# A new order of stages in a hybrid attention and convolution layer: norms woven into projections, attention inside the GLU stage

**Profiler page.** One profiled execution on the slowest core, in us unless ns is written; L12 is line 12 of the kernel. 1 busy time (PEld: TensorE's weight loads), 2 busy tenths in 40 slices (PEclk: granted clock), 3 DMA queues, 4 the chain that ended last, 5 costly groups with the idle time before them and its releaser, 6 DMA issues.

```text
span 1211.1 us, 18845 instructions; the slowest of 8 cores (1197.1 to 1211.1 us)
## 1 busy us (share of the span) xinstructions
PE 1086.6 (90%) x7496; PEld 594.8 (49%) x7496; DVE 482.5 (40%) x946; ACT 387.0 (32%) x633; POOL 99.0 (8%) x164
## 2 busy tenths in 40 slices
PE   1499999999999988899916999999999999888995
PEld 1366565344644456344415666554464444654442
DVE  3612212453323446355556111216442144553554
ACT  4623323460212256111146223324412122741111
POOL 0000000000300034000000000000021000530000
PEclk9999999999999999999956999999999999989998
DMA  9947664352856059656597357662635440994443
GB/s 247 213 78 135 115 123 77 81 110 35 112 79 86 3 94 157 134 196 215 186 250 161 60 118 136 112 126 47 113 55 86 70 70 1 147 194 116 173 151 127
DMA packets 87094, 145.05 MB, mean 120 GB/s; under 512 B 5728, under 2 KB 71264, under 8 KB 79584
## 3 DMA queue, kind: packets, MB, share of 16 engines
q0 software_dynamic: 66080, 65.01, 37.9%
q1 hardware_dynamic: 20928, 78.84, 19.6%
HBM read 174.79 MB, written 16.78 MB: 158 GB/s over the span
## 4 chain that ended last, share of the span: by engine, by line
PE 81%; DMA 7%; SPq 3%; DVE 3%; ACT 2%; issue 2%; another core or an unknown queue 0%; POOL 0%; POOLq 0%; ACTq 0%; DVEq 0%
PE bank L948 19%; PE bank L593 9%; PE bank L770 9%; PE bank L808 9%; PE bank L515 8%; PE bank L521 7%; PE bank L563 5%; PE bank L682 5%; DMA arena<-x_ext 4%; SPq L151 3%; PE bank L738 3%; PE bank L856 2%; PE bank L850 2%; DMA arena<-arena 2%; PE bank L873 1%
## 5 line engine op out<-in xcount | busy, mean ns | idle before, releaser
L948 PE MATMUL bank<-arena 128*128 128x512 bf16 x1024 | 225.2, 383 | 6.4 <-DMA arena<-w_out 5.1
L948 PEld LDWEIGHTS bank<-arena 128*128 128x128 bf16 x1024 | 100.8, 99 | 130.3 <-issue 12.4
L515 PE MATMUL bank<-arena 128*128 128x352 bf16 x768 | 126.5, 319 | 2.7 <-DVE arena L435 2.7
L521 PE MATMUL bank<-arena 128*128 128x352 bf16 x768 | 122.5, 313 | 0.0
L808 PE MATMUL bank<-arena 128*128 128x512 bf16 x512 | 115.4, 379 | 0.0
L593 PE MATMUL bank<-arena 128*128 128x512 bf16 x512 | 112.7, 383 | 1.6 <-DVE arena L634 1.6
L770 PE MATMUL bank<-arena 128*128 128x512 bf16 x512 | 112.5, 383 | 0.0
L534 DVE TENSOR_TENSOR arena<-arena 128x352 bf16<-128x352 f32 x48 | 25.2, 526 | 206.9 <-ACT arena L531 206.9
L416 PE MATMUL bank<-arena 128*128 128x128 bf16 x288 | 33.6, 310 | 74.6 <-DVE arena L407 63.8
L515 PEld LDWEIGHTS bank<-arena 128*128 128x128 bf16 x768 | 75.3, 99 | 48.8 <-issue 8.3
L958 ACT ACTIVATE arena<-arena 128x2048 bf16<-128x2048 f32 x16 | 30.6, 1912 | 208.3 <-DVE arena L952 208.3
(11 more groups left out here) (96 smaller groups left out, 1246.6 us busy)
## 6 DMA issues: line engine op xcount, KB each, us to landing
arena<-w_in POOLq DMA_DIRECT2D x20, 2048.0 KB, 19.6
arena<-x_ext SPq DMA_DIRECT2D x34, 1024.0 KB, 11.9
arena<-w_out POOLq DMA_DIRECT2D x8, 2048.0 KB, 41.3
out<-arena SPq DMA_DIRECT2D x16, 1024.0 KB, 3.9
arena<-arena SPq DMA_DIRECT2D x64, 66.0 KB, 4.0
arena<-arena SPq DMA_DIRECT2D x64, 65.9 KB, 3.7
arena<-arena SPq DMA_DIRECT2D x64, 65.9 KB, 3.8
arena<-arena SPq DMA_DIRECT2D x64, 65.8 KB, 4.0
```

The lines of the kernel that those rows point to most:

```text
L515: cx.op('pe', lambda e, k=k, bv=bv, st=st, n=n: e.matmul(out=bank[bv][:, 0:n], lhsT=wbuf.ap[:, k, cc * 256:cc * 256 + 128], rhs=xT.ap[:, k ...
L521: cx.op('pe', lambda e, k=k, bg=bg, st=st, n=n: e.matmul(out=bank[bg][:, 0:n], lhsT=wbuf.ap[:, k, cc * 256 + 128:cc * 256 + 256], rhs=xT.a ...
L948: cx.op('pe', lambda e, k=k, by=by, j=j, woc=wo_ch[nb]: e.matmul(out=bank[by], lhsT=mixT.ap[:, k, j * 128:(j + 1) * 128], rhs=woc.ap[:, k, ...
```

**Old kernel.**

- time of the kernel before: 1216.6 us median of 2 runs (1213.21 to 1220.0)
- profiled execution: 1212.65 us; span of its slowest core 1211.1 us (cores 1197.1 to 1211.1)
- PE busy: 1086.6 us (90% of the span)
- DVE busy: 482.5 us (40%)
- ACT busy: 387.0 us (32%)
- POOL busy: 99.0 us (8%)
- DMA: 145.05 MB, mean 120 GB/s
- mean granted TensorE clock: 0.965 to 0.971 over the cores

**Reference program.**

```python
h = rms_norm(x, pre_norm_g)                    # x: (1, 16384, 2048) float32
p = h @ w_in + b_in                            # 2048 -> 5376 columns
q, k, v, g_attn, glu_val, glu_gate, g_conv = split(p, (1024, 128, 128, 1024, 1024, 1024, 1024))
q = partial_rope(q, cos, sin)                  # 16 heads of 64, rotary on the first 16
k = partial_rope(k, cos, sin)                  # 2 kv heads
attn = sliding_window_attention(q, k, v, sinks) * silu(g_attn)   # window 128, blocks of 128
c = glu_val * sigmoid(glu_gate)
c = causal_depthwise_conv(c, w_dw, 31 taps) + b_dw
c = silu(layer_norm(c, ln_g, ln_b))            # over 1024 channels
conv = (c @ w_pw + b_pw) * silu(g_conv)
y = concat([attn, conv]) @ w_out + b_out       # 2048 -> 2048
x = x + rms_norm(y, post_norm_g)
```

**Modification.** The whole program body is written anew with the same tiling of tokens. In the first superblock, one tile's transposes are followed by its q columns of the first half and, from the fourth tile on, its k and v. The second superblock's norms and transposes stand inside the first's output projection, and its halo is not computed again: k, v and the GLU tail are kept. Attention stands inside the GLU stage, two units per channel chunk; scores are four 512-column matmuls on half the array's rows, the mask is a multiplication after exp, and output and denominator are column-packed matmuls in transposed layout, so no transposes back are needed. Sigmoid becomes a tanh form. LayerNorm's sums are added up on GpSimd in float32, and summed over channels by four float32 matmuls per superblock. w_out is loaded after LayerNorm.

```diff
-              p1_a(0)
-              p1_a(1)
-              for j in range(NTS):
-                  p1_b(j)
-                  if j + 2 < NTS:
-                      p1_a(j + 2)
...
-                      def _stats(t2=t2, yb=yb, yq=yq, c=c):
-                          cx.op('pe', lambda e: e.matmul(
-                              out=bank[mean_b[t2]], lhsT=ones_bf, rhs=yb.ap, start=(c == 0), stop=(c == 7)),
-                              R=[yb, cst_bf], W=[BK[mean_b[t2]]])
-                          cx.op('pe', lambda e: e.matmul(
-                              out=bank[msq_b[t2]], lhsT=ones_bf, rhs=yq.ap, start=(c == 0), stop=(c == 7)),
-                              R=[yq, cst_bf], W=[BK[msq_b[t2]]])
...
-              its = [(qi, j) for qi in range(2) for j in range(1, NTS)]
-              NI = len(its)
-              for step in range(NI + 2):
-                  if step < NI:
-                      att_s1(its[step][0], its[step][1], step % 2)
-                  if 1 <= step <= NI:
-                      att_s2(its[step - 1][0], its[step - 1][1], (step - 1) % 2)
-                  if step >= 2:
-                      att_s3(its[step - 2][0], its[step - 2][1], (step - 2) % 2)
-
...
+        def p1_bufs(s):
+            if s == 0:
+                xs = [mk(O_Y + i * 8192, [D], F32) for i in range(3)]
+                xns = [mk(O_Y + 24576 + i * 4096, [D], BF16) for i in range(2)]
+            else:
+                xs = [mk(O_AT + 8192, [D], F32)]
+                xns = [mk(O_XT + 32768, [D], BF16)]
+            return xs, xns, mk(O_AT + 16384, [D], F32)
...
+                for n, j in enumerate(order):
+                    p1_b(0, j, xns[n])
+                    if n + 3 < 9:
+                        p1_load(0, order[n + 3], n + 3, bufs)
+                    if n + 2 < 9:
+                        xns[n + 2] = p1_a(0, order[n + 2], n + 2, bufs)
+                    if j > 0:
+                        b_ = q_a(0, j, wq0)
+                        later(lambda j=j, b_=b_: q_b(0, j, b_))
+                    if n == 3:
+                        for jj in order[0:4]:
+                            kb = kv_a(jj)
+                            later(lambda jj=jj, kb=kb: kv_b(jj, kb))
+                    elif n > 3:
+                        kb = kv_a(j)
+                        later(lambda j=j, kb=kb: kv_b(j, kb))
+            else:
+                wq0, wq1 = nxt["wq"]
+                for j in range(1, 9):
+                    kb = kv_a(j)
+                    later(lambda j=j, kb=kb: kv_b(j, kb))
+                for j in range(1, 9):
+                    b_ = q_a(0, j, wq0)
+                    later(lambda j=j, b_=b_: q_b(0, j, b_))
...
+            ysum = mk(O_MIX + 24576, [SUP], F32)
+            qsum = mk(O_MIX + 28672, [SUP], F32)
...
+            rot["list"] = [0, 1]
+            if s == 0:
+                GRP = [(96, 0, 352), (448, 352, 352), (800, 704, 352)]
+            else:
+                GRP = [(0, 32, 512), (512, 544, 512)]
...
+                cx.op('act', lambda e: e.activation(
+                    out=u.ap[:, 0:n], in_=bank[bg][:, 0:n], func=AF.Tanh, scale=0.5,
+                    bias=bgh.ap[:, c:c + 1]), R=[BK[bg], bgh], W=[u])
+                cx.op('dve', lambda e: e.scalar_tensor_tensor(
+                    out=hg.ap[:, h0:h0 + n], in0=u.ap[:, 0:n], scalar=1.0, in1=v.ap[:, 0:n], op0=ALU.add, op1=ALU.mult),
+                    R=[u, v], W=[hg])
...
+                if c == 0:
+                    cx.op('pool', lambda e: e.tensor_copy(out=yss, in_=ysl), R=[yT[c]], W=[ysum] + mixhi)
+                    cx.op('act', lambda e: e.activation(out=qss, in_=ysl, func=AF.Square), R=[yT[c]], W=[qsum])
+                else:
+                    sb_ = sq[cnt["y"] % 2]
+                    cnt["y"] += 1
+                    cx.op('act', lambda e: e.activation(out=sb_.ap, in_=ysl, func=AF.Square), R=[yT[c]], W=[sb_])
+                    cx.op('pool', lambda e: e.tensor_tensor(out=yss, in0=yss, in1=ysl, op=ALU.add),
+                          R=[yT[c], ysum], W=[ysum])
+                    cx.op('pool', lambda e: e.tensor_tensor(out=qss, in0=qss, in1=sb_.ap, op=ALU.add),
+                          R=[sb_, qsum], W=[qsum])
+            SB = [4, 5, 6, 7]
+            OB, DB = 2, 3
+            def att_s(ui):
+                g, j = units[ui]
+                pt = PTb[ui % 2]
+                for kb in range(2):
+                    kt = j - 1 + kb
+                    for eh in range(2):
+                        b = SB[kb * 2 + eh]
+                        cx.op('pe', lambda e, b=b, eh=eh, kt=kt: e.matmul(
+                            out=bank[b].rearrange("p (t q) -> p t q", q=128),
+                            lhsT=kT.ap[64 * eh:64 * eh + 64, g, kt * 128:(kt + 1) * 128],
+                            rhs=MIX.ap[64 * eh:64 * eh + 64, 4 * g:4 * g + 4, (j - 1) * 128:j * 128],
+                            start=True, stop=True, tile_position=(64 * eh, 0)),
+                            R=[kT_t[kt]] + [mix_t[4 * g + t][j - 1] for t in range(4)], W=[BK[b]])
+                for kb in range(2):
+                    b = SB[kb * 2]
+                    cx.op('act', lambda e, b=b, kb=kb: e.activation(
+                        out=pt[kb].ap.rearrange("p h q -> p (h q)"), in_=psum[:, b * 512:b * 512 + 1024],
+                        func=AF.Exp, scale=0.125), R=[BK[b], BK[b + 1]], W=[pt[kb]])
+                    mk_ = mcur_bf if kb == 1 else (mprevf_bf if (s == 0 and j == 1) else mprev_bf)
+                    cx.op('dve', lambda e, kb=kb, mk_=mk_: e.tensor_tensor(
+                        out=pt[kb].ap, in0=pt[kb].ap,
+                        in1=mk_.unsqueeze(1).broadcast_to([128, 8, 128]), op=ALU.mult), R=[pt[kb], cst_bf], W=[pt[kb]])
+            def att_o(ui):
+                g, j = units[ui]
+                pt = PTb[ui % 2]
+                d_, t_ = dr[ui % 2], tg[ui % 2]
+                for which in range(2):
+                    b = OB if which == 0 else DB
+                    for kb in range(2):
+                        kt = j - 1 + kb
+                        for eh in range(2):
+                            for dq in range(2):
+                                q4 = eh * 2 + dq
+                                lhs = V.ap[:, kt, g, 32 * dq:32 * dq + 32] if which == 0 else ones32.ap
+                                cx.op('pe', lambda e, b=b, kb=kb, eh=eh, q4=q4, lhs=lhs: e.matmul(
+                                    out=bank[b][32 * q4:32 * q4 + 32, :], lhsT=lhs,
+                                    rhs=pt[kb].ap[:, 4 * eh:4 * eh + 4, :].rearrange("p h q -> p (h q)"),
+                                    start=(kb == 0), stop=(kb == 1), tile_position=(0, 32 * q4)),
+                                    R=[V_t[kt], ones32, pt[kb]], W=[BK[b]])
...
+                cx.op('dve', lambda e: e.reciprocal(out=d_.ap, in_=d_.ap), R=[d_], W=[d_])
+                cx.op('pool', lambda e: e.tensor_tensor(
+                    out=MIX.ap[:, 4 * g:4 * g + 4, (j - 1) * 128:j * 128],
+                    in0=t_.ap.rearrange("p (t q) -> p t q", q=128), in1=d_.ap.rearrange("p (t q) -> p t q", q=128),
+                    op=ALU.mult), R=[t_, d_], W=[mix_t[4 * g + t][j - 1] for t in range(4)])
...
+            units = [(g, j) for g in range(2) for j in range(1, 9)]
+            wgc = [None, None]
+            for c in range(8):
+                if c == 2:
+                    wgl[2] = wload(w_in_v, 2304 + 1024)
+                if c == 4:
+                    wgl[3] = wload(w_in_v, 2304 + 1536)
+                if c == 6:
+                    wgc[0] = wload(w_in_v, 4352)
+                glu_group(c, 0)
+                att_s(2 * c)
+                glu_group(c, 1)
+                if len(GRP) == 3:
+                    att_s(2 * c + 1)
+                    glu_group(c, 2)
+                glu_fin(c)
+                if len(GRP) == 2:
+                    att_s(2 * c + 1)
+                att_o(2 * c)
+                if c > 0:
+                    conv_taps(c - 1, 0)
+                    conv_taps(c - 1, 1)
+                conv_shuffle(c)
+                att_o(2 * c + 1)
+            wgc[1] = wload(w_in_v, 4864)
+            rot["list"] = [0, 1, 2, 3]
...
+            gconv(0)
+            gconv(1)
+            conv_taps(7, 0)
+            conv_taps(7, 1)
...
+            gconv(2)
+            for t2 in range(2):
+                for src, b in ((ysum, 4 + t2), (qsum, 6 + t2)):
+                    cx.op('pe', lambda e, src=src, b=b, t2=t2: e.matmul(
+                        out=bank[b], lhsT=ones_f.ap, rhs=src.ap[:, t2 * 512:(t2 + 1) * 512], start=True, stop=True),
+                        R=[src, ones_f], W=[BK[b]])
...
+            wo = [None] * 4
+            for i in range(2):
+                cx.dma('pool', WO[i].ap, w_out_v[:, :, i * 512:(i + 1) * 512], s_wo[i], W=[WO[i]])
+                wo[i] = WO[i]
+            wo[2] = wload(w_out_v, 1024)
+            rot["list"] = list(range(8))
...
+            wo[3] = wload(w_out_v, 1536)
```

(217 more changed lines are left out.)

923 lines of the change are left out of this document (366 added, 557 removed).

**Estimate beforehand.** TensorE was taken to bound the kernel wherever projections run, with time to be won in its waits and low-yield stretches. Savings of 151 us less 30 of new waits, net 121 off 1216.6, gave 1096 us; 8 in 10 for 1055 to 1145.

**After the run.** Run time went up by 4.1%.

The changed kernel takes 1266.23 us (median of 11 runs, lowest 1258.82) against 1213.48 us (median of 10): a ratio of 1.0412, 95% interval 1.0387 to 1.0438. It is slower by 4.1%, where 1096 us was predicted.

The account below looks back on a forecast made before the run.

Parts of the forecast that it names:

- 30 us for all new waits: Interleaved norms and output projection: one x buffer, one xn buffer and late w_out were set to cost 30 us.
- 15 us within the output projection: 38 saved: Second norm stage, 53 us before: shrinks to eight sets of transposes, 15 us inside the output projection, saving 38 us.
- the single x buffer: Interleaved norms: one x buffer, with one xn buffer, paces them; part of the 30 us of new waits.
- In the first, half of q and all of kv fill waits: I take 25: First norm stage: some 45 us of q and kv passes fill waits; x and weights arrive slowly, so 25 us saved.
- 16 units cost 21 us instead of 54: 66 in all: Attention inside the GLU stage: 1.3 us per unit, saving 33 us per superblock, 66 us in all.
- LayerNorm's statistics fall from 24 to about 7: 17 saved: LayerNorm's statistics passes on TensorE: fall from 24 us to about 7, saving 17 us.
- The halo, no longer recomputed: 5: Second superblock's halo: not computed again, saving 5 us.
- w_out may arrive after its turn: Output projection weights, now loaded late, may come too late; part of the 30 us of new waits.
- The other side: GLU chunks stretch to 30 us, 16 give back 152 us, about 1248 us; slower by over 2% had chance 0.05.

Follow-up runs that it names:

- The best kernel tried: Changed kernel with convolution tracking by halves and x loads first, the first superblock's norm weave undone (k, v, q after all tiles): 1184.49 us, 0.9778 of the kernel before.

**Why the prediction was wrong.**

The prediction was 1096 us, 121 us below the kernel before; measured were 1266 us, 4.1% above it. **The main cause: work that feeds TensorE, the woven norms above all, waits for work that was only placed ahead of it on the same in-order queue.** Three edits that took no work and no weave out, but issued the x loads ahead of the stores, put the transposes one tile ahead, and tracked the convolution's output in halves, brought the kernel from 1.041 to 0.987 of the time before, 66 us; the first of them alone gave 33 us. I had summed what TensorE does, and charged 30 us for all new waits; TensorE's busy time did fall by 41 us, but its idle time rose by 100 us (1269.3 - 1045.3 against 1211.1 - 1086.6).

- **"15 us within the output projection: 38 saved" (the second norms, 53 us long before, were to cost only their transposes): failed, the largest error.** Output projection and norms took 212.5 us together, 45 us more than one after the other; in the median of the cores it was 33 us more. A round of two norms and one output tile ran as one chain of 34 us: x load, square, norm, post norm, store, next x load. I had named the single x buffer as the risk; the order of the queue cost more. With the load issued ahead of the store, and the buffer still single, the round took 22 us and the kernel fell from 1.041 to 1.014 of before, 33 us. That undid the loss and saved nothing: the stretch then took 166 to 171 us on the four cores read, against 161 to 170 one after the other, so none of the 38 us came. A further 20 us stands at the end of the stretch: VectorE waits for the last residual load (13.7 us), which starts only when the single residual buffer is free, and k's bias and rope queue behind it, while TensorE's first k transposes wait 20.5 us. That was read from the chain alone; no edit of it was tried, and none gave x a second buffer.
- **"In the first, half of q and all of kv fill waits: I take 25" (the first norms): failed.** The stage up to the attention gate took 169.8 us against 136.1 us for the same work before. The first q matmul waited until 46.0 us for its weights, and then each tile took about 10 us: VectorE and ScalarE copied a tile's transposes only after the bias and rope of the tile before, so q waited some 3.6 us per tile and then ran at the lower clock (16 passes in 5.3 us, not 3.45). Transposes one tile ahead brought the gate forward to 154.2 us, but the wait came back at the norm and the rope. With the weave of this stage undone, and the halves and the x loads kept as edited, the gate started at 143.2 us and the kernel took 0.978 of before, against 0.987 with the weave in its better order. So hiding 45 us of matmuls was worth less than nothing here.
- **"16 units cost 21 us instead of 54: 66 in all" (attention inside the GLU stage): right in what TensorE does, wrong in what the stage takes.** A unit's four score matmuls take 0.54 us and its sixteen column-packed ones 0.86, 1.4 us for the 1.3 predicted. But GLU and attention together fell only from 205.5 to 192.2 and from 202.4 to 188.8 us, 27 us, and of these some 12 us are LayerNorm's passes, which stood in the GLU stage before and left it (56 of them, 0.216 us each), and some 4 us the halo. So attention gave back about 11 of the 66 us. Of the missing part 20 us is one dependency that need not exist: ScalarE's copy of the second half of a convolution chunk waited for GpSimd's sum of the first half, since both were one tile. Tracked in halves, the kernel fell by 20 us (1.041 to 1.025). In that kernel 11.4 us of the first superblock are still waits for VectorE (masks, denominators, the halo's flag), and the granted clock was 0.96 there, against 1.00 in the GLU stage before.
- **"LayerNorm's statistics fall from 24 to about 7: 17 saved": 7 is right, 24 was not.** The float32 matmuls took 7.2 us. The 24 us was the sum of two rows whose matmuls overlap: a pass has a mean of 380 ns in its row, but in the chain of before they follow one another every 0.22 us (106.93, 107.15, 107.36 us), so the 64 passes took about 14 us and 7 us were saved. GpSimd's sums cost more elsewhere: they are the link in the wait of 20 us above.
- **"The halo, no longer recomputed: 5": about right.** In the second superblock a GLU chunk takes four groups of 3.45 us instead of six of 2.39, 4 us over eight chunks, and one tile of k and v (1.8 us) is gone.
- **"w_out may arrive after its turn": wrong**; TensorE waited 0.9 us for it.
- **The other side, chunks of 30 us for VectorE's load and switches between exp and tanh: right in sign, wrong in cause.** The reciprocal took 3.34 us, as forecast, but a chunk took 24.1 us, VectorE was busy for 111 of 192 us, and the line of the exp had two table loads in the whole run. With the reciprocals in place and the tracking in halves, a chunk took 21.0 us.
- Not foreseen: the end. The last tile is stored in quarters, and each quarter's sum waits 2.4 us for the store of the one before, as the tile is tracked whole; from the start of the last square to the end it took 17.5 us against 11.6 before. It was not tried apart.

The best kernel tried, 1184 us, is still 88 us above the forecast. Its chain, read term by term against the kernel before, says where: GLU and attention took 183.3 and 178.4 us, so attention gave some 30 of 66 us, the second norms none of 38 (171 us for that stretch), the first norms cost 7 instead of saving 25, and the statistics gave 7 of 17. These shortfalls add up to some 116 us, of which the forecast had allowed 30. That is a reading of one trace; no run took these parts apart.

The Trainium skill, "TensorE: Matmul & The Clock Gate", section "Architectural detail: the array is 16× 32×32, not 1× 128×128", states that ScalarE and VectorE work strictly first in, first out. The trace agrees: one set of transposes ended at 51.9 us, and ScalarE's copy of it began at 53.35 us, after a cast that had waited for a rope of the tile before.

**What to carry to other kernels.**

When stages are woven together, write down for each engine and each DMA queue what stands ahead of the operation that feeds TensorE, and what that waits for; a price in TensorE passes says nothing of it. Take that price from the spacing of matmuls in the chain, as the mean of a row counts overlapping matmuls twice. Issue a load as soon as its buffer is free, ahead of stores that wait for compute, and track a tile in the pieces that are written and read apart. Weave a stage in only if its whole chain, load, ScalarE and VectorE in turn, is shorter than the matmuls between; else run it apart, as the first norms here.

**What was not expected of the hardware.**

- The first weight load took 44.28 us in the changed kernel, 43.55 us in the one with the three edits, and 42.77 us when there the two weight loads behind it on GpSimd's queue started only after it. Loads behind it on that queue cost it next to nothing; what shares the time with it are the loads of x and of constants on SyncE's queue, and no run moved those.
- A short wait can cost twice. After the 3.4 us wait that ended at 55.3 us, the granted clock was 0.55 in the next 3.6 us, the lower level of 1.2 GHz, and 0.94 after that; 16 passes of 512 columns took 5.3 us and not 3.45.
- GpSimd's copies of 32 columns took 1.13 us each, and those of 128 columns 0.29 us. In the changed kernel one of the former ran from 314.10 to 315.23 us, beside a VectorE product with two inputs in SBUF that ran from 313.94 to 315.16 us. The Trainium skill, "SBUF — State Buffer", section "Who interferes with whom", states that such an instruction contends with one of GpSimd that reads SBUF, and calls the pair of ports that they share an exclusive lock. The trace agrees in these ends, and no run here tried the copy alone.
